# A mixture-of-experts block: each 2 MB weight chunk loaded as two transfers of 1 MB, with a wait for each

### What does this kernel compute?

```python
def moe_ffn(h, router_w, router_b, w_gate, b_gate, w_up, b_up, w_down, b_down):
    logits = (tok @ router_w + router_b).astype(jnp.float32)
    top_logit, top_e = lax.top_k(logits, TOP_K)          # 4 of 32 experts
    top_w = jax.nn.softmax(top_logit, axis=-1)
...
    def expert_block(args):
        e, idx = args
        xb = tok_pad[idx]
        g = jnp.minimum(xb @ w_gate[e] + b_gate[e], SWIGLU_LIMIT)
        u = jnp.clip(xb @ w_up[e] + b_up[e], -SWIGLU_LIMIT, SWIGLU_LIMIT)
        a = (u + 1.0) * (g * jax.nn.sigmoid(SWIGLU_ALPHA * g))
        return a @ w_down[e] + b_down[e]
```

### Which lines change?

Each chunk is loaded by two transfers, rows 0 and 1 and rows 2 and 3 of each partition, so runs of 8 KB. The second has a semaphore of its own. TensorE waits for the first before a chunk's matmuls and for the second before the third of its four rows. In the narrow path of gate and up it waits for both chunks' first halves, and then for both second halves. SyncE waits for both halves of the expert before. The w_ple_gate and w_in transfers are as they were.

```diff
@@ -241,6 +241,7 @@
             "d_wout", "d_ple", "d_bdn", "d_gains", "d_tail", "d_wpg"))
         d_bias = sem("d_bias")
         d_w = [sem(f"d_w{c}") for c in range(CHUNKS)]
+        d_w2 = [sem(f"d_w2_{c}") for c in range(CHUNKS)]
         names = ("V Y total a aTe aTs aTt aTv cnt conv dT dTs df dout en eraw ers essq estd ew ex f1 fa fd fdif "
                  "fin fo fs fsq fstd fsum fsum2 g gate gm gsig gx gxs h2 h2T h2Ts h2Tv hi hres hsq hstd kim "
                  "kims kr kre kres lam lame lamp lgt load16 mix mixa mixh nm1 nmx ny nys o onehot opened pb "
@@ -257,6 +258,11 @@
         def next_expert_rows(w, ex, c):
 
             return w[0, AHEAD_OF_ROUTE:NE][bass.ds(ex, 1), 512 * c:512 * c + 512].rearrange("a (p j) n -> p (a j) n", j=4)
+
+        def load_halves(q, c, to, rows):
+
+            q.dma_start(to[:, 0:2], rows[:, 0:2]).then_inc(d_w[c], 16)
+            q.dma_start(to[:, 2:4], rows[:, 2:4]).then_inc(d_w2[c], 16)
 
         def slot_of(turn, c):
 
@@ -306,7 +312,7 @@
 
             def load_first(ex, c):
                 w, half_ = CH[c]
-                sp.dma_start(wslot[slot_of(ex, c)], expert_rows(a[w], ex, half_)).then_inc(d_w[c], 16)
+                load_halves(sp, c, wslot[slot_of(ex, c)], expert_rows(a[w], ex, half_))
 
             sp.wait_ge(s["proj"], 4)
             sp.dma_start(wout, a["w_out"][0].rearrange("(k p) n -> p k n", p=P)).then_inc(d_wout, 16)
@@ -324,6 +330,7 @@
             sp.wait_ge(s["mix"], 4)
             for c in range(3):
                 sp.wait_ge(d_w[c], 16)
+                sp.wait_ge(d_w2[c], 16)
                 load_first(1, c)
             sp.wait_ge(s["opened"], 4)
             sp.dma_start(bple, a["b_ple_gate"][0:1, :].to_broadcast([P, D])).then_inc(d_tail, 16)
@@ -348,7 +356,8 @@
                             for c, (w, half_) in enumerate(CH):
                                 sp.wait_ge(s["used"], earlier + (c + 4) if c < 3 else before + (c - 2))
                                 sp.wait_ge(d_w[c], landed)
-                                sp.dma_start(wslot[slot_of(t, c)], next_expert_rows(a[w], ex, half_)).then_inc(d_w[c], 16)
+                                sp.wait_ge(d_w2[c], landed)
+                                load_halves(sp, c, wslot[slot_of(t, c)], next_expert_rows(a[w], ex, half_))
                     sp.wait_ge(d_w[0], 16)
 
             turn_ = sp.value_load(table[0:1, TS + NE:TS + NX], min_val=0, max_val=2)
@@ -956,10 +965,12 @@
                         at = D * (bk - 4) + 512 * hh
                         pe.matmul(ps[bk][64 * hh:64 * hh + 64, :], onehot, bias3[:, at:at + 512], start=True, stop=False)
 
-            def gate_up(c, w):
+            def gate_up(c, w, landed):
 
                 bk = 4 + c % 2
                 for j in range(4):
+                    if j == 2:
+                        pe.wait_ge(d_w2[c], landed)
                     k = 4 * (c // 2) + j
                     for hh in range(2):
                         m = pe.matmul(ps[bk][64 * hh:64 * hh + 64, :], xg[:, SLOTS * k:SLOTS * k + SLOTS],
@@ -973,9 +984,12 @@
                     pe.matmul(ps[4][NARROW * q:NARROW * q + NARROW, :], onehot[:, 0:NARROW], bias3[:, at:at + 512],
                               start=True, stop=False)
 
-            def gate_up_narrow(c, wg, wu):
+            def gate_up_narrow(c, wg, wu, landed):
 
                 for j in range(4):
+                    if j == 2:
+                        pe.wait_ge(d_w2[c], landed)
+                        pe.wait_ge(d_w2[c + 1], landed)
                     k = 4 * (c // 2) + j
                     for q in range(4):
                         m = pe.matmul(ps[4][NARROW * q:NARROW * q + NARROW, :], xg[:, SLOTS * k:SLOTS * k + NARROW],
@@ -983,9 +997,11 @@
                                       start=False, stop=k == KD - 1)
                 m.then_inc(s["used"], 2)
 
-            def down_narrow(c, w):
+            def down_narrow(c, w, landed):
 
                 for j in range(4):
+                    if j == 2:
+                        pe.wait_ge(d_w2[c], landed)
                     at = SLOTS * j + NARROW * (c - 4)
                     for hh in range(2):
                         q = 2 * hh + j % 2
@@ -993,9 +1009,11 @@
                                       w[:, j, 512 * hh:512 * hh + 512], start=c == 4 and j < 2, stop=c == 5 and j >= 2)
                 m.then_inc(s["used"], 1)
 
-            def down(c, w):
+            def down(c, w, landed):
 
                 for j in range(4):
+                    if j == 2:
+                        pe.wait_ge(d_w2[c], landed)
                     at = P * j + SLOTS * (c - 4)
                     for hh in range(2):
                         m = pe.matmul(ps[7][64 * hh:64 * hh + 64, :], actT[:, at:at + SLOTS], w[:, j, 512 * hh:512 * hh + 512],
@@ -1015,7 +1033,7 @@
             block_table()
             for c, between in enumerate((expert_table, loads_before, None, None)):
                 pe.wait_ge(d_w[c], 16)
-                gate_up(c, wslot[slot_of(0, c)])
+                gate_up(c, wslot[slot_of(0, c)], 16)
                 if between is not None:
                     between()
             pe.wait_ge(s["tabr"], 4)
@@ -1061,14 +1079,14 @@
                                     with pe.If(turn_ == t):
                                         for c in range(4, CHUNKS):
                                             pe.wait_ge(d_w[c], loaded + 16)
-                                            down_narrow(c, wslot[slot_of(t, c)])
+                                            down_narrow(c, wslot[slot_of(t, c)], loaded + 16)
                                 pe.wait_ge(s["gxs"], b + 1)
                             with pe.If(narrow <= 0):
                                 for t in (2, 1, 0):
                                     with pe.If(turn_ == t):
                                         for c in range(4, CHUNKS):
                                             pe.wait_ge(d_w[c], loaded + 16)
-                                            down(c, wslot[slot_of(t, c)])
+                                            down(c, wslot[slot_of(t, c)], loaded + 16)
                                 pe.wait_ge(s["gxs"], b + 1)
                             with pe.If(b * CHUNKS + 1 <= blocks):
                                 loaded_ = pe.value_load(table[0:1, bass.ds(b + (TB + 1), 1)], min_val=0, max_val=16 * NX)
@@ -1083,7 +1101,7 @@
                                             for c in (0, 2):
                                                 pe.wait_ge(d_w[c], loaded_ + 16)
                                                 pe.wait_ge(d_w[c + 1], loaded_ + 16)
-                                                gate_up_narrow(c, wslot[slot_of(t, c)], wslot[slot_of(t, c + 1)])
+                                                gate_up_narrow(c, wslot[slot_of(t, c)], wslot[slot_of(t, c + 1)], loaded_ + 16)
                                     pe.wait_ge(s["gxs"], b + 1)
                                 with pe.If(narrow_n <= 0):
                                     open_biases()
@@ -1091,7 +1109,7 @@
                                         with pe.If(turn_n == t):
                                             for c in range(4):
                                                 pe.wait_ge(d_w[c], loaded_ + 16)
-                                                gate_up(c, wslot[slot_of(t, c)])
+                                                gate_up(c, wslot[slot_of(t, c)], loaded_ + 16)
                                     pe.wait_ge(s["gxs"], b + 1)
                             pe.wait_ge(s["gxs"], b + 1)
```

### What does the profiler show before the change?

One profiled execution on the slowest core, in us unless ns is written; L12 is line 12 of the kernel. 1 busy time (PEld: TensorE's weight loads), 2 busy tenths in 40 slices (PEclk: granted clock), 3 DMA queues, 4 the chain that ended last, 5 costly groups with the idle time before them and its releaser, 6 DMA issues.

```text
span 1161.9 us, 19324 instructions
## 1 busy us (share of the span) xinstructions
PE 951.5 (82%) x6682; PEld 423.9 (36%) x6683; DVE 248.9 (21%) x573; ACT 257.6 (22%) x393; POOL 30.7 (3%) x18
## 2 busy tenths in 40 slices
PE   6999999998987688899876666686666668999686
PEld 5667644333333233343332222232222223433232
DVE  2432765112121111111121111110110111111124
ACT  3113313112123111221221111111111111222114
POOL 0060102000000000000000000000000000000000
PEclk9999999899999899999998788898888879999998
DMA  9952235199999999999999999999999999999950
GB/s 328 378 222 76 95 145 217 39 387 432 429 389 429 428 429 428 429 427 373 428 428 430 428 428 430 427 430 426 430 427 429 428 429 428 429 427 430 426 223 37
DMA packets 40603, 420.65 MB, mean 362 GB/s; under 512 B 4935, under 2 KB 6248, under 8 KB 16776
## 3 DMA queue, kind: packets, MB, share of 16 engines
q1 hardware_dynamic: 40584, 420.38, 86.7%
HBM read 419.31 MB, written 1.05 MB: 362 GB/s over the span
## 4 chain that ended last, share of the span: by engine, by line
DMA 47%; PE 46%; issue 3%; DVE 2%; ACT 1%; SPq 0%; DVEq 0%; ACTq 0%
DMA ring<-in_w_up 46%; PE bank L965 9%; PE bank L981 6%; PE bank L1001 5%; PE bank L649 5%; PE bank L947 3%; PE bank L992 2%; PE bank L1118 2%; PE bank L818 2%; PE bank L937 2%; PE bank L643 1%; DMA ring<-in_w_down 1%; PE bank L698 1%; PE bank L790 1%; PE bank L844 1%
## 5 line engine op out<-in xcount | busy, mean ns | idle before, releaser
L981 PE MATMUL bank<-ring,work 128*32 128x512 f32 x1600 | 226.2, 721 | 113.1 <-DMA ring<-in_w_up 111.6
L965 PE MATMUL bank<-ring,work 128*64 128x512 f32 x704 | 159.1, 604 | 12.0 <-DMA ring<-in_w_up 5.6
L981 PEld LDWEIGHTS bank<-ring,work 128*32 128x32 f32 x1600 | 64.8, 129 | 258.2 <-issue 257.5
L1465 DVE TENSOR_SCALAR work<-bank 64x512 f32<-64x512 f32 x25 | 17.1, 683 | 455.0 <-PE bank L981 455.0
L947 PE MATMUL bank<-work 64*128 64x512 f32 x288 | 73.0, 624 | 26.5 <-issue 26.5
L992 PE MATMUL bank<-ring,work 128*32 128x512 f32 x800 | 91.0, 595 | 3.4 <-issue 2.9
L965 PEld LDWEIGHTS bank<-ring,work 128*64 128x64 f32 x704 | 50.5, 139 | 113.0 <-issue 92.4
L582 ACT ACTIVATE work<-work 64x512 f32<-64x512 f32 x25 | 15.8, 631 | 332.9 <-DVE work L1466 332.9
L1001 PE MATMUL bank<-ring,work 128*64 128x512 f32 x352 | 78.0, 595 | 7.2 <-issue 6.3
L937 PE MATMUL bank<-small,work 128*128 128x64 bf16 x1776 | 72.4, 199 | 1.4 <-DVE small L1358 1.4
L649 PE MATMUL bank<-ring 128*128 128x256 f32 x320 | 71.5, 382 | 1.0 <-DVE ring L1164 1.0
(11 more groups left out here) (268 smaller groups left out, 708.1 us busy)
## 6 DMA issues: line engine op xcount, KB each, us to landing
ring<-in_w_gate SPq DMA_DIRECT2D x62, 2048.0 KB, 28.8
ring<-in_w_up SPq DMA_DIRECT2D x62, 2048.0 KB, 29.2
ring<-in_w_down SPq DMA_DIRECT2D x62, 2048.0 KB, 29.2
ring<-in_w_in SPq DMA_DIRECT2D x6, 2048.0 KB, 15.0
ring<-in_w_out SPq DMA_DIRECT2D x1, 4096.0 KB, 17.2
ring<-in_w_ple_gate SPq DMA_DIRECT2D x2, 2048.0 KB, 30.7
h<-in_x SPq DMA_DIRECT2D x2, 512.0 KB, 4.3
ring<-in_dft SPq DMA_DIRECT2D x4, 256.0 KB, 10.4
```

Source lines behind the costliest of these rows:

```text
L965: m = pe.matmul(ps[bk][64 * hh:64 * hh + 64, :], xg[:, SLOTS * k:SLOTS * k + SLOTS], w[:, j, 512 * hh:512 * hh + 512], start=False, stop=k ...
L981: m = pe.matmul(ps[4][NARROW * q:NARROW * q + NARROW, :], xg[:, SLOTS * k:SLOTS * k + NARROW], (wg, wu)[q // 2][:, j, 512 * (q % 2):512 * ...
```

### How long did it take before?

| what | value |
|---|---|
| time, median of 3 runs | 1168.72 us (1163.88 to 1168.89) |
| the profiled execution's own time | 1163.8 us |
| its span | 1161.9 us |
| TensorE matmuls busy | 951.5 us (82%) |
| VectorE busy | 248.9 us (21%) |
| ScalarE busy | 257.6 us (22%) |
| read from HBM | 419.31 MB, 362 GB/s over the span |
| chain that ended last | DMA 47%, PE 46%, issue 3%, DVE 2% |
| chunk loads | 186 of 2048 KB |

### Faster or slower?

Slower: a run takes 0.81% more time than it did.

The changed kernel takes 1175.99 us (median of 6 runs, 1173.60 to 1178.56), the kernel before 1166.24 us in the same runs: a ratio of 1.0081, 95% interval 1.0061 to 1.0101. The first three runs of before, from which the prediction started, had their median at 1168.72. The profiled executions span 1173.5 and 1161.9 us.

What follows compares the result with a forecast made beforehand. The prediction took the expert loads' DMA stream to bound the kernel: 1168.7 + 11 (packets and signals) - 3 (end) - 1 (where TensorE holds up the loads) = about 1176 us, range 1162 to 1191.

Steps and rivals of the forecast that it cites:

- the expert loads set the pace: Where the change acts, in most stretches after 260 us: DMA share 1.01 at 428 GB/s, TensorE busy 70.84 of 100 us.
- The price of the added packets: Expert loads: eight more packets per engine and chunk at 12 ns each, 17 us over about 180 chunks, taken as 11 us.
- the extra signals: Expert loads: one more signal per chunk, its cost included in the estimated 11 us added.
- The end of the kernel: After the last w_up chunk: half of 32 matmul records (6.33 us) move ahead before VectorE starts, minus 3 us.
- One microsecond back where TensorE holds up the loads: Two 30 us dips at 391 and 374 GB/s lose 2.6 and 3.8 us; only 1 us comes back.
- The rival, 8 KB packets as fast as 16 KB ones: Whole kernel: no packet cost, tail gives 3 us, dips half of 6.4 us, about 1162 us; faster by over 0.5%: chance 0.15.

### Why was the prediction right?

The changed kernel took 1175.99 us where 1176 was forecast, slower by 0.81% (0.61 to 1.01%). The closeness is luck in part: the forecast added 7 us to a median of 1168.7, and the kernel before ran at 1166.24 in the runs of the comparison, so the loss was 9.8 us.

The main cause is the length of the contiguous runs. With 8 KB runs instead of 16 KB each chunk brings 8 more packets to every DMA engine, and the stream falls from 428 to 422 GB/s. With only the runs cut to 8 KB, and one transfer and one signal per chunk kept, the kernel took 1176.05 us. With two transfers and two signals of 16 KB runs (even and odd partitions) it took 1165.64 us, 0.9998 times the kernel before.

- That the expert loads set the pace: right. The DMA share is 1.01 and TensorE is busy about 70 us in 100 in the steady stretches, before and after; a TensorE that starts sooner brings no byte sooner.
- The price of the added packets. It was read as 12 ns each from the input projection's stretch of 2 KB runs (378 GB/s), 17 us over some 180 chunks, and taken as 11 us because small transfers slowed that stretch too. The right cause, sized a little low: the packets measured 9 to 10 ns each, 0.08 us on each chunk of 4.89, and the stream of expert loads grew by 13.1 us. The reading of 12 ns was indeed too high. Cutting the runs to 4 KB (410 GB/s, 24 more packets) gave 9.4 ns each, so the price goes by the packet.
- That the extra signals cost something within those 11 us: no cost was found. The kernel with two transfers of even and odd partitions has all extra signals, and it took 0.9998 times the kernel before (0.9985 to 1.0012).
- The end of the kernel, forecast 3 us shorter: right in kind, as far as the traces show. From the last w_up landing VectorE started after 3.70 us instead of 6.36, and the part of the span behind that landing shrank by 2.3 us. With TensorE made to wait for both halves VectorE started after 5.31 us and that part was 62.6 us instead of 60.1. How large the gain is depends on the clock that TensorE gets in its last burst, and the times don't resolve it: waiting for both halves took 1179.59 us, but one transfer with 8 KB runs, where nothing starts early either, took 1176.05, as the changed kernel did.
- One microsecond back where TensorE holds up the loads: not seen as a gain of the early start. The stretch from 320 to 350 us lost less (405 of 422 GB/s instead of 391 of 428), but that from 520 to 550 us lost as much as before (370 against 374), and one transfer with 8 KB runs, where nothing starts early, shows 406 at 320 us too. What comes back there comes from a slower stream, not from a faster TensorE.
- The rival, 8 KB packets as fast as 16 KB ones and 1162 us, falls with 422 GB/s.

The parts of the two profiled executions sum to their spans: +0.9 us before the stream, +13.1 in it, -2.3 behind it, 11.6 us in all, 1173.5 against 1161.9. The forecast had 11, -3 and -1. The 11.6 us are more than the 9.8 between the medians because the profiled execution of before was one of its fastest (1163.88 us).

### What carries over to other kernels?

Where a stream of loads sets the pace, cutting a transfer so that the consumer can start on the first part was worth about one part's work at the very end (1.6 to 2.7 us here) and nothing that shows in between; it must not shorten the contiguous runs. Price the runs first: the nanoseconds of a packet on each DMA engine (9 to 10 here) times the packets added, over every byte of the stream, against a single saving. If two signals per tile are wanted, leave each run whole and spread each transfer over the upper and the lower half of the partitions, as with even and odd ones.

### What did the runs show of the hardware?

Two transfers of 64 neighbouring partitions each (0 to 63, then 64 to 127) moved 212 GB/s with the engines busy all the time, and the same bytes over even and odd partitions 428 to 429. The Trainium skill, "SBUF — State Buffer", section "Door 1: The DMA port swizzle", has partitions 0 to 63 on one half of the 16 ports into SBUF and 64 to 127 on the other, and lets bit 0 of the number change no port. It would give half the rate to the first cut and the full rate to the second; the two runs agree. The two cuts also read different rows of HBM in each transfer, which no run separates. The same page of the Trainium skill, section "Can I just issue two DMAs to hit both halves?", answers no, and here too the transfers to the two halves, queued one behind the other, did not add up.

Doubling the transfers from 186 of 2 MB to 372 of 1 MB, every one with its own signal, cost nothing measurable in a queue that is kept full for most of the kernel (0.9998, 0.9985 to 1.0012, with 16 KB runs over even and odd partitions).

From 560 to 800 us a packet of 16 KB took 614.5 ns on average before, one of 8 KB 313.7 in the changed kernel and one of 4 KB 163.8, so halving the length doesn't quite halve the time.

SyncE's issue instructions took up to 0.34 us with one transfer of 16 KB runs and up to 0.60 us with two. With shorter runs some were held longer: up to 2.37 us for one issue with 8 KB runs in one transfer, 5.66 us in the changed kernel and 10.21 us with 4 KB runs. The median time from issue to landing was 29.2 us before and 29.7 with 8 KB runs in one transfer, so held issues alone did not shorten it; it was 26.8 with 16 KB runs in two transfers, where none was held, 25.5 in the changed kernel and 23.5 with 4 KB runs (w_up in each). The DMA share stayed at 1.01 to 1.03 in all of them. What sets the limit at which an issue is held was not measured.
